# Mixture-of-experts stage: TensorE runs the first gate and up products of the next block ahead of a block's down products, with two transposed row blocks

**Profile.** One profiled execution on the slowest core, in us unless ns is written; L12 is line 12 of the kernel. 1 busy time (PEld: TensorE's weight loads), 2 busy tenths in 40 slices (PEclk: granted clock), 3 DMA queues, 4 the chain that ended last, 5 costly groups with the idle time before them and its releaser, 6 DMA issues.

```text
span 1811.6 us, 21590 instructions
## 1 busy us (share of the span) xinstructions
PE 1470.8 (81%) x8206; PEld 836.3 (46%) x8207; DVE 398.0 (22%) x884; ACT 269.1 (15%) x544; POOL 333.5 (18%) x522
## 2 busy tenths in 40 slices
PE   3679999999999999299977878787777777799972
PEld 2678888788889745233322222222222222233320
DVE  1633433442442232611010101010101010011104
ACT  2312312323231212001000000000000000001001
POOL 2453434344241000101101010101010010101110
PEclk8787898799789998599999999999999999999996
DMA  9451331232130544097999999999999999866995
GB/s 324 129 150 49 99 104 52 87 110 92 54 109 24 194 145 165 8 379 324 420 420 420 421 421 420 421 421 420 420 420 420 420 417 411 355 270 281 420 421 210
DMA packets 135826, 491.27 MB, mean 271 GB/s; under 512 B 14188, under 2 KB 66188, under 8 KB 86108
## 3 DMA queue, kind: packets, MB, share of 16 engines
q1 hardware_dynamic: 119648, 468.21, 64.6%
q0 software_dynamic: 12624, 13.57, 2.4%
q10 hardware_dynamic: 3532, 9.21, 1.6%
HBM read 495.86 MB, written 25.50 MB: 288 GB/s over the span
## 4 chain that ended last, share of the span: by engine, by line
PE 43%; DMA 43%; DVE 7%; ACT 3%; issue 3%; SPq 1%; ACTq 0%; POOL 0%; DVEq 0%; POOLq 0%
DMA ws<-in_w_down 39%; PE ps L664 13%; PE ps L880 8%; PE ps L869 6%; PE ps L789 4%; PE ps L726 3%; PE ps L757 3%; ACT arena L1000 2%; DVE arena L1183 2%; DMA ws<-in_w_in 1%; PE ps L744 1%; DMA ws<-in_w_up 1%; PE ps L809 1%; PE ps L627 1%; DVE small L1206 1%
## 5 line engine op out<-in xcount | busy, mean ns | idle before, releaser
L869 PE MATMUL ps<-ws,arena 128*64 128x512 f32 x2240 | 519.4, 612 | 139.1 <-DMA ws<-in_w_gate 79.5
L869 PEld LDWEIGHTS ps<-ws,arena 128*64 128x64 f32 x2240 | 160.9, 140 | 495.5 <-issue 322.6
L664 PE MATMUL ps<-ws_r 128*128 128x274 f32 x1600 | 300.4, 308 | 9.7 <-issue 9.7
L880 PE MATMUL ps<-ws,arena 128*64 128x512 f32 x1120 | 253.8, 598 | 45.4 <-DVE arena L1397 30.3
L664 PEld LDWEIGHTS ps<-ws_r 128*128 128x128 f32 x1600 | 250.7, 205 | 16.4 <-issue 15.1
L376 POOL TENSOR_TENSOR held<-small 128x1 f32<-128x1 f32 x195 | 38.6, 201 | 1086.6 <-ACT arena L1082 631.4
L664 PE MATMUL ps<-arena_r,ws_r 128*128 128x274 f32 x800 | 176.9, 305 | 0.0
L880 PEld LDWEIGHTS ps<-ws,arena 128*64 128x64 f32 x1120 | 75.2, 136 | 199.8 <-issue 124.6
L1394 DVE TENSOR_TENSOR arena<-arena,ps 128x512 f32<-128x512 f32 x35 | 24.1, 688 | 632.8 <-PE ps L869 632.8
L664 PEld LDWEIGHTS ps<-arena_r,ws_r 128*128 128x128 f32 x800 | 137.0, 204 | 0.0
L507 POOL TENSOR_TENSOR ws_r<-ws,ws_r 128x1024 fp32r<-128x1024 f32 x48 | 117.5, 2449 | 3.8
(11 more groups left out here) (254 smaller groups left out, 1123.8 us busy)
## 6 DMA issues: line engine op xcount, KB each, us to landing
ws<-in_w_gate SPq DMA_DIRECT2D x64, 2048.0 KB, 26.7
ws<-in_w_down SPq DMA_DIRECT2D x64, 2048.0 KB, 26.5
ws<-in_w_up SPq DMA_DIRECT2D x64, 2048.0 KB, 26.9
ws<-in_w_ada SPq DMA_DIRECT2D x12, 2048.0 KB, 8.8
ws<-in_w_in SPq DMA_DIRECT2D x48, 512.0 KB, 3.8
ws<-yc_dram SPq DMA_DIRECT2D x4, 1024.0 KB, 8.1
merged<-in_x_prompt SPq DMA_DIRECT2D x4, 512.0 KB, 5.7
biasq_dram<-bias_dram POOLq DMA_DIRECT2D x1, 2048.0 KB, 16.3
```

What stands on the lines that cost most here:

```text
L664: last = nc.tensor.matmul(ps[:, 2 * buf + h, 0:HALF], w[:, k, :], x[:, k, HALF * h:HALF * h + HALF], start=(k == 0 and part == 0), stop=(k ...
L869: last = nc.tensor.matmul(ps[CAP * e:CAP * e + CAP, m, :], xT[:, 4 * c + k, CAP * e:CAP * e + CAP], w[:, e, k, :], start=(c == 0 and k == ...
L880: last = nc.tensor.matmul(ps[CAP * e:CAP * e + CAP, 4 + h, :], hTm[:, 2 * c + k, CAP * e:CAP * e + CAP], w[:, e, k, 512 * h:512 * h + 512] ...
```

**Timings so far.**

| what | value |
|---|---|
| time, median of three runs (lowest to highest) | 1814.07 us (1812.19 to 1815.24) |
| profiled execution: its span | 1811.6 us |
| PE busy, share of the span | 1470.8 us (81%) |
| VectorE, ScalarE, GpSimd busy | 398.0, 269.1, 333.5 us |
| chain that ended last | PE 43%, DMA 43% (39% of it `ws<-in_w_down`) |
| gate and up products (L869), down products (L880) | 519.4 us, 253.8 us |
| idle before L869, most of it ended by | 139.1 us, DMA ws<-in_w_gate 79.5 us |
| 880 to 1400 us: DMA share, GB/s | 1.01 to 1.02, 420 to 421 |
| 820 to 840, 840 to 860 us: GB/s | 343, 276 |
| 1600 to 1620, 1620 to 1640, 1640 to 1660 us: GB/s | 371, 289, 233 |
| granted clock of PE from 1000 to 1200 us | 0.97 |

**Task.**

```python
expert_id = g_idx * EXPERTS_PER_GROUP + e_idx        # two experts per token
...
def expert_block(args):
    xb, e = args
    return (jax.nn.silu(xb @ w_gate[e]) * (xb @ w_up[e])) @ w_down[e]
```

**Modification.** TensorE's order per block becomes: second half of the block's gate and up products (slots 2 and 3), transposes of the rows of the block after next, first half of the next block's gate and up products (slots 0 and 1), transposes of the hidden rows, down products (slots 4 and 5). The transposed rows `xT` and the PSUM banks of the gate and up products are doubled, and rows are gathered four blocks ahead. The last blocks (31 to 34) keep the old order (`alone`).

```diff
-AHEAD = 2
+AHEAD = 4
...
-        xT = region(o + 2 * D, D).rearrange("p (k n) -> p k n", k=KT8)
+        xT = region(o + 2 * D, D).rearrange("p (k n) -> p k n", k=KT8), region(o + 11 * D, D).rearrange("p (k n) -> p k n", k=KT8)
+        UP_BANK, XT_BANK, HT_BANK = (0, 2), (6, 7), 6
...
             def gather_and_scatter(i, blk, u):
 
-                pool.wait_ge(mxT_mm, blk + 1)
-                pool.wait_ge(xg_ld[u], 16 * i + 16)
+                pool.wait_ge(mxT_mm, blk + 3)
+                pool.wait_ge(xg_ld[u], 16 * i + 32)
...
-            def rows_transposed(i, u):
+            def rows_transposed(i, blk, u):
 
                 pe.wait_ge(xg_ld[u], 16 * i + 16)
+                if not (isinstance(blk, int) and blk == 0):
+                    pe.wait_ge(mxT_act, blk)
+                    pe.wait_ge(mxT_dve, blk)
...
             def hidden_transposed(blk):
                 pe.wait_ge(hm_rdy, blk + 1)
+                pe.wait_ge(mxT_act, blk + 3)
...
-                rows_transposed(i + u, 1 - u)
-                hidden_transposed(blk)
+            def gate_up(blk, u, c, loaded):
+                if c == 0:
+                    pe.wait_ge(mxT_act, blk + 1)
+                    pe.wait_ge(mxT_dve, blk + 1)
+                for m in range(2):
+                    s = 2 * c + m
+                    pe.wait_ge(slot_ld[s], loaded)
+                    w = ws2[s].rearrange("p e (k n) -> p e k n", k=4)
+                    for k in range(4):
+                        for e in range(2):
+                            last = nc.tensor.matmul(ps[CAP * e:CAP * e + CAP, UP_BANK[u] + m, :], xT[u][:, 4 * c + k, CAP * e:CAP * e + CAP],
+                                                    w[:, e, k, :], start=(c == 0 and k == 0), stop=(c == 1 and k == 3))
+                    last.then_inc(slot_used[s], 1)
+
+            def down(loaded):
                 for c in range(2):
                     pe.wait_ge(slot_ld[4 + c], loaded)
...
+            def half_ahead(i, blk, u):
+
+                loaded, then_loaded = load_of(blk), load_of(blk + 1)
+                gate_up(blk, u, 1, loaded)
+                rows_transposed(i + 1, blk + 2, u)
+                gate_up(blk + 1, 1 - u, 0, then_loaded)
+                hidden_transposed(blk)
+                down(loaded)
+
+            def alone(i, blk, u, first=0):
+
+                loaded = load_of(blk)
+                for c in range(first, 2):
+                    gate_up(blk, u, c, loaded)
+                rows_transposed(i + 1, blk + 2, u)
+                hidden_transposed(blk)
+                down(loaded)
+
+            for u in range(2):
+                rows_transposed(0, u, u)
             pe.wait_ge(oinfo_rdy, 1)
-            with pe.Fori(0, NPAIR // 2) as i:
+            gate_up(0, 0, 0, load_of(0))
+            with pe.Fori(0, NPAIR // 2 - 1) as i:
                 for u in range(2):
-                    block_of_pair(i, 2 * i + u, u)
+                    half_ahead(i, 2 * i + u, u)
+            half_ahead(NPAIR // 2 - 1, NPAIR - 2, 0)
+            alone(NPAIR // 2 - 1, NPAIR - 1, 1, first=1)
...
             def hidden(blk, u):
                 act.wait_ge(slot_used[2], blk + 1)
-                nc.scalar.activation(sg, ps[:, 0, :], ACT.Silu).then_inc(silu_rdy, 1)
+                nc.scalar.activation(sg, ps[:, UP_BANK[u], :], ACT.Silu).then_inc(silu_rdy, 1)
                 act.wait_ge(slot_used[3], blk + 1)
-                rows_out(blk + 1)
+                rows_out(blk + 2, u)
...
```

More of the change, by code:

```diff
@@ L587, in gather_and_scatter @@
                 hold(nc.gpsimd).then_inc(y_free, 1)
-            for u in range(2):
-                ch(pool.tensor_copy(cur[:, u:u + 1], toki[:, u:u + 1]))
-                gather(u, u)
+            for blk in range(AHEAD):
+                u = blk % 2
+                if blk >= 2:
+                    pool.wait_ge(mxT_mm, blk - 1)
+                    pool.wait_ge(xg_ld[u], 16)
+                    hold(nc.gpsimd)
+                ch(pool.tensor_copy(cur[:, u:u + 1], toki[:, blk:blk + 1]))
+                gather(blk, u)
             with pool.Fori(0, NPAIR // 2) as i:
@@ L838, in _ @@
             last.then_inc(slot_mm, 1)
-            def rows_transposed(i, u):
+            def rows_transposed(i, blk, u):
                 pe.wait_ge(xg_ld[u], 16 * i + 16)
+                if not (isinstance(blk, int) and blk == 0):
+                    pe.wait_ge(mxT_act, blk)
+                    pe.wait_ge(mxT_dve, blk)
                 src = xg[:, u, :].rearrange("q (p k) -> q k p", k=KT8)
                 for k in range(KT8):
-                    last = nc.tensor.transpose(ps[:, 2 + k // 4, P * (k % 4):P * (k % 4) + P], src[:, k, :], ident[:, :])
+                    last = nc.tensor.transpose(ps[:, XT_BANK[k // 4], P * (k % 4):P * (k % 4) + P], src[:, k, :], ident[:, :])
                 last.then_inc(mxT_mm, 1)
@@ L850, in hidden_transposed @@
                 pe.wait_ge(hm_rdy, blk + 1)
+                pe.wait_ge(mxT_act, blk + 3)
                 src = hh_.rearrange("q (p k) -> q k p", k=4)
                 for k in range(4):
-                    last = nc.tensor.transpose(ps[:, 6, P * k:P * k + P], src[:, k, :], ident[:, :])
+                    last = nc.tensor.transpose(ps[:, HT_BANK, P * k:P * k + P], src[:, k, :], ident[:, :])
                 last.then_inc(hTm_mm, 1)
                 pe.wait_ge(hTm_rdy, blk + 1)
[L857 to L871, removed]
-                rows_transposed(i + u, 1 - u)
-                hidden_transposed(blk)
+            def gate_up(blk, u, c, loaded):
[12 more added lines that the diff above has]
+            def down(loaded):
                 for c in range(2):
@@ L883, in block_of_pair, with load_of @@
                     last.then_inc(slot_used[4 + c], 1)
-            rows_transposed(0, 0)
+            def load_of(blk):
+                return pe.value_load(oinfo[0:1, bass.ds(blk + O_LD, 1)], min_val=16, max_val=16 * NPAIR)
+            def half_ahead(i, blk, u):
[14 more added lines that the diff above has]
+                rows_transposed(0, u, u)
             pe.wait_ge(oinfo_rdy, 1)
-            with pe.Fori(0, NPAIR // 2) as i:
+            gate_up(0, 0, 0, load_of(0))
+            with pe.Fori(0, NPAIR // 2 - 1) as i:
                 for u in range(2):
-                    block_of_pair(i, 2 * i + u, u)
+                    half_ahead(i, 2 * i + u, u)
+            half_ahead(NPAIR // 2 - 1, NPAIR - 2, 0)
+            alone(NPAIR // 2 - 1, NPAIR - 1, 1, first=1)
             with pe.Fori(0, NOVER // 2) as i:
@@ L893, in _ @@
                 with pe.If(there > 0):
-                    block_of_pair(i + NPAIR // 2, 2 * i + NPAIR, 0)
+                    alone(i + NPAIR // 2, 2 * i + NPAIR, 0)
                     next_there = pe.value_load(oinfo[0:1, bass.ds(2 * i + (O_THERE + 1), 1)], min_val=0, max_val=1)
                     with pe.If(next_there > 0):
-                        block_of_pair(i + NPAIR // 2, 2 * i + (NPAIR + 1), 1)
+                        alone(i + NPAIR // 2, 2 * i + (NPAIR + 1), 1)
         @block.scalar
@@ L1069, in _, with rows_out @@
             nc.scalar.activation(dex, dlt, ACT.Exp).then_inc(dex_rdy, 1)
-            def rows_out(blk):
+            def rows_out(blk, u):
                 act.wait_ge(mxT_mm, blk + 1)
-                nc.scalar.activation(xT[:, 0:4, :], ps[:, 2, :].rearrange("p (k n) -> p k n", k=4), ACT.Copy).then_inc(mxT_act, 1)
+                nc.scalar.activation(xT[u][:, 0:4, :], ps[:, XT_BANK[0], :].rearrange("p (k n) -> p k n", k=4), ACT.Copy).then_inc(mxT_act, 1)
             def hidden(blk, u):
                 act.wait_ge(slot_used[2], blk + 1)
-                nc.scalar.activation(sg, ps[:, 0, :], ACT.Silu).then_inc(silu_rdy, 1)
+                nc.scalar.activation(sg, ps[:, UP_BANK[u], :], ACT.Silu).then_inc(silu_rdy, 1)
                 act.wait_ge(slot_used[3], blk + 1)
-                rows_out(blk + 1)
+                rows_out(blk + 2, u)
                 act.wait_ge(slot_used[5], blk + 1)
@@ L1082, in hidden @@
                 nc.scalar.activation(yb[:, u, 0:512], ps[:, 4, :], ACT.Copy).then_inc(y_act, 1)
-            rows_out(0)
+            for u in range(2):
+                rows_out(u, u)
             with act.Fori(0, NPAIR // 2) as i:
@@ L1385, in _, with rows_out @@
             V.tensor_copy(oinfo[:, :], obuf[0:1, :]).then_inc(oinfo_rdy, 1)
-            def rows_out(blk):
+            def rows_out(blk, u):
                 dve.wait_ge(mxT_mm, blk + 1)
-                V.tensor_copy(xT[:, 4:8, :], ps[:, 3, :].rearrange("p (k n) -> p k n", k=4)).then_inc(mxT_dve, 1)
+                V.tensor_copy(xT[u][:, 4:8, :], ps[:, XT_BANK[1], :].rearrange("p (k n) -> p k n", k=4)).then_inc(mxT_dve, 1)
             def hidden(blk, u):
@@ L1393, in hidden @@
                 dve.wait_ge(slot_used[3], blk + 1)
-                V.tensor_tensor(hh_, sg, ps[:, 1, :], ALU.mult).then_inc(hm_rdy, 1)
-                rows_out(blk + 1)
```

(4 more changed lines are left out.)

**After the run.** Slower: a run takes 2.7% more time than it did.

| | before | changed |
|---|---|---|
| time, median | 1814.65 us | 1861.19 us |
| lowest to highest | 1812.19 to 1815.38 | 1855.79 to 1864.44 |
| ratio, 95% interval | | 1.0269 (1.0241 to 1.0297) |
| span of the profiled execution | 1811.6 us | 1858.5 us |
| PE busy | 1470.8 us | 1492.8 us |

A forecast was written before the change was run, and what follows sets the result against it. The prediction took weight transfers to bound the kernel where the change acts, with TensorE in slack. Its terms summed to 22 + 12 + 7 = 41 us of loss, giving 1855 us, between 1832 and 1884; slower 89%.

The forecast's parts named there:

- What sets the time in these stretches: Where the change acts, weight transfers set the time: 31.1 us per pair, 5.2 us per slot; TensorE has slack.
- A dry queue for 1.0 us per pair, 22 us in all: Slot 4's request plus fresh start, 11.4 us, against 10.4 us outstanding: queue dry about 1 us per pair, over 22 pairs.
- 12 us around the first second block: Around 817 to 845 us: next pair's slot 4 requested some 16 us later, its slot 5 landing about 12 us later.
- 7 us for the two such pairs near 1600 us: Two pairs with a second block add about 7 us, the last of it worked off before the final three blocks.
- The way to the other side: Slots 0 and 1 of second blocks freed earlier, half of roughly 35 us idle transfer filled: 1797 us; faster 6%.

**Why the prediction was right, and which of its terms were off.**

The prediction was slower, 1855 us; the kernel took 1861.19 us. The main cause of the slowdown is that the weight queue runs dry once in each pair, because the down products, whose end lets SyncE request slots 4 and 5, now wait behind the next pair's slot 1; the requests go out in a fixed order, so all later ones wait with them. The number that shows it: with the down products put back ahead of the next block's first products, and everything else of the change kept, the kernel took 1809.47 us against 1810.51 us for the kernel before. With the new order on the 22 single-block pairs alone it took 1848.95 us. And with TensorE's new order untouched, but the requests sent in the order of use, a single-block pair took 30.95 us, as before.

- **What sets the time in these stretches: right.** The prediction took it to be the transfers, with TensorE in slack. They moved 419 GB/s over the single-block pairs before and 393 GB/s after, and the time per pair went from 30.97 to 32.56 us. TensorE's new order could save nothing there as long as the transfers moved no more than before: 420 GB/s is also what the best runs here reached over these pairs.
- **A dry queue for 1.0 us per pair, 22 us in all: right in kind, too small.** It was 1.56 us and 34.2 us, over the 22 pairs 4 to 25. The term had three parts. The transfers outstanding when slot 1 lands were put at 10.4 us, from the mean of 5.2 us per slot; slots 2 and 3 take 9.9 us, as the gather and the scatter, which are in the mean, run beside slots 5 and 1 (landings 5.5 and 5.7 us behind those of the slots before). That is 0.5 us, the largest part. The time to slot 4's request was put at 8.9 us; it is 9.1 us in the mean (8.86 where TensorE ran at full clock, up to 9.6 elsewhere). And 2.5 us for a fresh request beside its data was 0.2 us too much: slot 4 lands 7.3 us after its request, a slot's 5.0 us included. So 9.1 + 2.3 - 9.9 = 1.5 us. The Trainium skill, in "DMA: Bandwidth & Descriptors", section "Anatomy of one DMA — SWDGE (gpsimd) path", gives a fixed cost of about 2.0 us besides the data; it was taken on another issuing path, and the 2.3 us here are near it.
- **12 us around the first second block: right in kind, too large.** The first request for the pair after it comes 70.8 us after the stage's first request (71.6 before), but that for its slot 4 at 102.7 us (87.9 before), 15 us later where 16 were said. Slot 5 of pair 3 lands 9.3 us later by that clock; 2.8 of them are there already at slot 5 of pair 1, before any second block.
- **7 us for the two such pairs near 1600 us: right.** It was 6.5 us, and the last three pairs, in the old order, gave back 1.0 us.
- **The way to the other side did not come.** The prediction named it at 1797 us: slots 0 and 1 freed earlier for the idle transfers around the second blocks, without a dry queue elsewhere. Even with the queue kept full over the single-block pairs, by requests in the order of use, the kernel took 1853.89 us, since a request for a slot still in use then held back those for slots long free. With only slot 0's products ahead it took 1822.70 us, against 1811.70 us before. No run kept the queue full in the single-block pairs and around the second blocks at once, so what the order could save there stays open.
- **A cause that the prediction did not weigh: the clock.** In the changed kernel TensorE's granted clock is 0.89 over these pairs instead of 0.98: after waiting 6.6 us for slot 0, the first products run at 1.2 GHz (granted clock 0.50), and 32 of them take 9.57 us instead of 7.04. It is not the main cause: with only slot 0's products ahead the clock is 0.89 too, and a pair takes 31.12 us. And where the changed kernel's slot 4 was requested after 8.85 us, as at full clock, it still landed 6.1 to 6.7 us behind slot 3, against 4.95 us in a full queue. The estimate for its own share is the 0.2 us by which the request comes later in the mean.
- **The errors offset each other in part.** 22 + 12 + 7 = 41 us were forecast; 34.2 + 9.3 + 6.5 - 1.0 = 49.0 us are there, less the 2.3 us by which this run entered the stage earlier: 46.7 us. That 1855 us came so near 1861.19 us is in part luck.

**What to carry to other kernels.**

When work is reordered on an engine that has slack, follow the buffers and not the engine: ask for each slot when it becomes free, and how much transfer is outstanding at that moment. If that is less than the work up to the next release plus the start of a fresh transfer, each round loses the difference, however idle the engine is. Leave more than the sum asks for: with the hidden transposes moved ahead the lead was in the mean 0.2 us longer than this sum asks for, and a pair still took 0.9 us more than before. Requests made in a fixed order should follow the order of last use; but then every request that waits for a late release blocks those behind it, so a stage with an uneven number of uses per buffer has to be checked at exactly those places.

**What the runs showed of the hardware that was not expected.**

A request that comes just before the queue empties isn't always in time. With the hidden transposes (and the wait for their copy) put before the next block's first gate and up products, slot 4 was requested 7.2 to 8.3 us after slot 1's landing, with slot 3 landing at 9.9 us; slot 4 then landed anywhere from 4.96 to 7.18 us behind slot 3, where 4.95 us is seamless. In pairs 8, 10 and 12 the request came 7.17 us after the landing alike, and the landings were 6.99, 7.16 and 4.98 us apart. With requests 4.7 to 6.3 us after the landing (only slot 0's products ahead) they were 4.95 to 5.5 us apart. What decides it was not tested.

The 2.3 us that a fresh request costs beside its data are not all ahead of the data. Around the changed kernel's request at 1036.21 us nothing moved from 1037.1 to 1037.2 us and 355 GB/s from 1037.2 to 1037.5 us, so its first data came about 1.0 us after it, followed by half a microsecond at 147 GB/s.

The clock followed the pattern of waits, not the amount of work. Over the single-block pairs TensorE is busy for 76 to 80% of the time in all these kernels, but with its waits gathered into one of 6.6 us per pair the granted clock is 0.89, and with the same products spread out in waits of about 1.3 us (requests in the order of use) it is 1.00. The Trainium skill, "TensorE: Matmul & The Clock Gate", section "What's actually happening", says that a gate halves the clock from 2.4 to 1.2 GHz by how busy the engine has been recently. The runs agree: 16 products took 3.65 us after short waits. After a wait of 6.43 us they took 5.24 us, with a granted clock of 0.50 from 1021.8 to 1025 us and 1.00 from 1026 us.
